# Four parts instead of three: the token split of an accumulating feed-forward product

**Profiler page.** How to read it: one execution, slowest core, us unless ns; L and a number is a source line. 1 busy time by engine, 2 the same in 40 slices (tenths; PEclk the granted TensorE clock), 3 DMA queues, 4 the chain that set the end, 5 groups by cost and what they waited for, 6 DMA issues and landing times. The chain is left out here.

```text
span 2999.9 us, 38692 instructions
## 1 busy us (share of the span) xinstructions
PE 2743.0 (91%) x15429; PEld 2524.5 (84%) x15429; DVE 1435.2 (48%) x2224; ACT 490.3 (16%) x710; POOL 713.0 (24%) x398
## 2 busy tenths in 40 slices
PE   8998766788988999999999999879999999999995
PEld 8998534445568999999999988879899999999983
DVE  4999145556634643333333337753643333333335
ACT  3121132223320310000000002130410000000003
POOL 3440120000012232322222322322232223322210
PEclk9997876999999999999999999989999999999998
DMA  4114820000021111111111111101011111111101
GB/s 156 57 36 151 199 99 1 0 1 1 1 102 36 36 43 42 42 42 48 42 42 42 42 35 29 49 29 43 29 47 44 42 42 42 42 44 47 42 7 60
DMA packets 79926, 145.01 MB, mean 48 GB/s; under 512 B 26398, under 2 KB 50206, under 8 KB 79390
## 3 DMA queue, kind: packets, MB, share of 16 engines
q1 hardware_dynamic: 55662, 125.49, 13.0%
q10 hardware_dynamic: 22640, 14.16, 1.6%
q0 software_dynamic: 1536, 4.20, 0.5%
HBM read 134.88 MB, written 13.07 MB: 49 GB/s over the span
## 5 line engine op out<-in xcount | busy, mean ns | idle before, releaser
L597 PE MATMUL PS<-XH,WH 128*128 128x364 f32 x3048 | 681.4, 332 | 50.5 <-DVE XL L1372 14.3
L544 POOL CAST WH<-RAW 128x1024 fp32r<-128x1024 f32 x177 | 208.6, 1179 | 1985.7 <-PE PS L597 1313.1
L597 PE MATMUL PS<-XL,WH 128*128 128x364 f32 x3048 | 677.5, 331 | 0.0
L597 PE MATMUL PS<-XH,WL 128*128 128x364 f32 x3048 | 677.3, 331 | 0.0
L597 PEld LDWEIGHTS PS<-XH,WH 128*128 128x128 f32 x3048 | 535.6, 190 | 52.8 <-issue 27.8
L597 PEld LDWEIGHTS PS<-XL,WH 128*128 128x128 f32 x3048 | 535.0, 190 | 0.0
L597 PEld LDWEIGHTS PS<-XH,WL 128*128 128x128 f32 x3048 | 534.3, 189 | 0.0
L546 POOL TENSOR_TENSOR WL<-RAW,WH 128x1024 fp32r<-128x1024 f32 x177 | 466.9, 2638 | 14.2
L578 PE MATMUL PS<-HH,WH 128*128 128x364 f32 x1056 | 354.1, 335 | 29.3 <-DVE Y L1825 15.1
L1825 DVE TENSOR_TENSOR Y<-Y,PS 128x364 f32<-128x364 f32 x480 | 254.1, 533 | 230.8 <-PE PS L583 225.8
L583 PE MATMUL PS<-HL,WH 128*128 128x364 f32 x1056 | 348.2, 330 | 0.0
(11 more groups left out here) (277 smaller groups left out, 2460.7 us busy)
## 6 DMA issues: line engine op xcount, KB each, us to landing
RAW<-wst SPq DMA_DIRECT2D x174, 512.0 KB, 3.3
XRAW<-xT SPq DMA_DIRECT2D x8, 546.0 KB, 10.6
Y<-xT SPq DMA_DIRECT2D x8, 546.0 KB, 7.0
yT<-Y ACTq DMA_DIRECT2D x3, 1456.0 KB, 9.7
PG<-cache SPq DMA_DIRECT2D x64, 64.0 KB, 2.2
PG<-cache ACTq DMA_DIRECT2D x64, 64.0 KB, 2.2
KVP<-cache POOLq DMA_DIRECT2D x32, 128.0 KB, 5.0
KVP<-cache SPq DMA_DIRECT2D x32, 128.0 KB, 3.7
```

Of the source, the lines that this page charges most:

```text
L544: pool.tensor_copy(WH[:, s, :], RAW[:, s, :]).then_inc(hi_done, 1)
L597: mm = pe.matmul(PS[:, 3 * bank_set + c, 0:CH], w, x[:, k, c * CH:(c + 1) * CH], start=(q == 0 and w is hi and x is XH), stop=(q == len(ks ...
```

**Old kernel.**

| what | value |
|---|---|
| median of 3 runs | 3002.04 us (2997.66 to 3003.87) |
| span of the profiled execution | 2999.9 us |
| PE (matmul) busy | 2743.0 us, 91% |
| PEld (weight load) busy | 2524.5 us, 84% |
| DVE (VectorE) busy | 1435.2 us, 48% |
| POOL (GpSimd) busy | 713.0 us, 24% |
| ACT (ScalarE) busy | 490.3 us, 16% |
| matmuls of `second` on HH and HL (L578, L582, L583) | 3 x 1056, 354.1 + 348.0 + 348.2 us |
| VectorE's adding sums (L1825) | 480, 254.1 us, 533 ns each |

**Reference program.**

```python
def _swiglu(x, w1, w3, w2):
    return (jax.nn.silu(x @ w1) * (x @ w3)) @ w2
...
x = _layer_norm(ALPHA * x + _swiglu(x, p['w1'][l], p['w3'][l], p['w2'][l]), p['ln2_g'][l], p['ln2_b'][l])
```

**Change tried.** In all rounds but the last of a layer, `second` on TensorE and `sums` on VectorE take the 1092 tokens in parts of 272, 272, 272 and 276 instead of three of 364. The order of the parts, the two banks and the place of HT behind six sums stay. The last round keeps its three parts. The counts of the semaphores follow: a round has 16 parts per bank instead of 12.

```diff
+Y_AT = (0, 272, 544, 816, TP)
+YN = len(Y_AT) - 1
+Y_STEP = KT * YN // 2
+Y_LAYER = Y_STEP * (FG - 1) + KT * NCH // 2
...
                     order = [(m, c) for c in range(NCH) for m in range(KT)] if last else \
-                        [(m, c) for m in range(KT) for c in range(NCH)]
+                        [(m, c) for m in range(KT) for c in range(YN)]
+                    edge = [c * CH for c in range(NCH + 1)] if last else Y_AT
...
-                        pe.wait_ge(y_free[e % 2], it * 12 + (e // 2 - 12 + 1 + 12 * FG * layer))
+                        pe.wait_ge(y_free[e % 2], it * Y_STEP + (e // 2 - Y_STEP + 1 + Y_LAYER * layer))
                         for q in range(2):
-                            mm = passes(PS[:, 6 + e % 2, 0:CH], weight((s + q) % RING, m * P),
-                                        (HH[:, q, c * CH:(c + 1) * CH], HL[:, q, c * CH:(c + 1) * CH]),
+                            mm = passes(PS[:, 6 + e % 2, 0:edge[c + 1] - edge[c]], weight((s + q) % RING, m * P),
+                                        (HH[:, q, edge[c]:edge[c + 1]], HL[:, q, edge[c]:edge[c + 1]]),
                                         q == 0, q == 1)
...
-                        y = Y[:, m, c * CH:(c + 1) * CH]
-                        acc = PS[:, 6 + e % 2, 0:CH]
-                        dve.wait_ge(y_full[e % 2], it * 12 + (e // 2 - 12 + 1 + 12 * pairs_done[0]))
+                        y = Y[:, m, edge[c]:edge[c + 1]]
+                        acc = PS[:, 6 + e % 2, 0:edge[c + 1] - edge[c]]
+                        dve.wait_ge(y_full[e % 2], it * Y_STEP + (e // 2 - Y_STEP + 1 + Y_LAYER * (pairs_done[0] // FG)))
```

More of the change, by code:

```diff
@@ L1281, in pair @@
                     if not first_pair:
-                        act.wait_ge(y_full[1], it * 12 + 12 * ht_base[0])
+                        act.wait_ge(y_full[1], it * Y_STEP + Y_LAYER * (ht_base[0] // FG))
                     act.activation(HH[:, q, :], HT[:, q, :], ACT.Copy).then_inc(hh_done[q], 1)
@@ L1828, in sums @@
                             for q in range(2):
-                                dve.wait_ge(y_free[q], 1 + 12 * (FG - 1 + pairs_done[0]) + (KT // 2) * (c + 1))
+                                dve.wait_ge(y_free[q], 1 + Y_STEP * (FG - 1) + Y_LAYER * (pairs_done[0] // FG) + (KT // 2) * (c + 1))
                             dve.sem_inc(ln_in, 1)
@@ L1851, in ffn @@
                 with dve.Fori(2, FG) as it:
-                    dve.wait_ge(y_free[0], it * 12 + (1 - 12 + 12 * pairs_done[0]))
-                    dve.wait_ge(y_free[1], it * 12 + (1 - 12 + 12 * pairs_done[0]))
+                    dve.wait_ge(y_free[0], it * Y_STEP + (1 - Y_STEP + Y_LAYER * (pairs_done[0] // FG)))
+                    dve.wait_ge(y_free[1], it * Y_STEP + (1 - Y_STEP + Y_LAYER * (pairs_done[0] // FG)))
                     step(it, False)
                 for q in range(2):
-                    dve.wait_ge(y_free[q], 1 + 12 * (FG - 1 + pairs_done[0]))
+                    dve.wait_ge(y_free[q], 1 + Y_STEP * (FG - 1) + Y_LAYER * (pairs_done[0] // FG))
                 L = 2 * (pairs_done[0] // FG) + 2
```

**Predicted.** The prediction took TensorE to bound the second feed-forward product: 3002 us before, plus 13 us for more matmuls and 13 us for longer waits on VectorE's sums, gave 3028 us, range 3014 to 3039 us.

**After the run.** Slower: a run takes 0.88% more time than it did.

| | before | after |
|---|---|---|
| median | 3001.95 us (2997.66 to 3003.87, 4 runs) | 3028.42 us (3026.45 to 3028.81, 4 runs) |
| ratio | | 1.0088, 95% interval 1.0074 to 1.0101 |
| span of the profiled execution | 2999.9 us | 3027.1 us |

Four lines of the page after: busy us, mean ns, and behind the bar the idle time of the engine ahead of them. The page puts the parts of 272, 276 and (in the last round) 364 into one group.

A forecast was written before the change was run, and what follows sets the result against it.

The forecast's parts named there:

- TensorE sets the pace in this product: Second feed-forward product: TensorE, busy 23.34 of 24 us, is the path; the weight queue and VectorE have time over.
- the waits at the round's start and behind HT grow: TensorE's two waits a round for VectorE's sums grow by 0.35 and 0.25 to 0.3 us, 12 to 13 us in all.
- a matmul has a fixed 0.0135 us: TensorE's matmuls in a round: 0.0135 us each beyond their columns, so 48 more cost 0.65 us, 13 us in all.
- the ring: Two banks between TensorE's parts and VectorE's sums; covering less, they lengthen two waits a round, 12 to 13 us in all.
- The way to a time that is not slower: Matmul time proportional to columns, VectorE's shorter sums offsetting two banks' lesser cover: 3003 us; chances faster 0.02, within 0.2% 0.06.

**Why the prediction was right in its total, and two of its terms were not.**

The kernel became 26.5 us slower because the two PSUM banks come back from VectorE too late for the shorter parts: in the starts of the matmuls, waits for them make up 25.2 of the 30.5 us that the twenty rounds lost, and the larger number of matmuls 5.3 us. 12.7 us are the growth of two large waits a round, where VectorE is held up by an evacuation of A or by the gated product HT; 12.5 us are small waits at the other parts, which the kernel before did not have.

With VectorE adding only 32 columns of a part (the rest left out) and the matmuls unchanged, four parts took 3001.9 us instead of 3028.4, and the small waits vanished. But three parts with that sum took 2981.7 us instead of 3001.9: with equal sums 20.2 us of the loss remain. So the length of the sum accounts for the small waits only; the large ones it shortens with three parts as well, and they differ because two short parts cover less of what holds VectorE up.

**That TensorE sets the pace in this product, so every wait lands on the end: right.** The granted clock was 1.00 in the rounds read before and after. With HT moved behind the sums, a wait of about 1 us a round vanished and the kernel with four parts went from 3028.4 to 3009.8 us. Three parts with the same edit went from 3001.9 to 2980.4 us (1.00 us a round saved with four parts, 0.83 with three), so HT is not the main part of the loss: without the wait for it four parts are 29.4 us slower than three.

**That the waits at the round's start and behind HT grow because two short parts cover less time: right, and in size.** 0.35 and 0.25 to 0.3 us a round were forecast, 12 to 13 us in all; 0.38 and 0.25 us were measured, 12.7 us. Subtracting the shorter sum (0.437 us estimated, 0.44 us measured) from the loss of cover was the right sum: with both sums cut to 32 columns there is nothing to subtract, and the two waits differed by 0.47 and 0.48 us, the whole loss of cover (12 matmuls, 1.98 us against 1.50). The waits themselves were read 0.1 us short (0.25 and 0.72 us; with the late second matmul 0.37 and 0.83), which their growth does not feel.

**That a matmul has a fixed 0.0135 us, so 48 more cost 0.65 us a round and 13 us in all: mis-sized.** The step that failed is "if a column takes one tick of 2.4 GHz". Within a part the starts are on average 0.1653 us apart at 364 columns and 0.1249 us at 272, so 92 columns are worth 0.0404 us, 0.44 ns each, and not 0.417; that leaves 0.0055 us fixed. Without waits four parts of an output tile took 3.01 us and three 2.98 us: 0.27 us a round, 5.3 us. The Trainium skill, page "TensorE: Matmul & The Clock Gate", section "Back-to-back issue gap", writes the isolated spacing of a matmul of N columns at the full clock as N / 2.4 + 2.5 ns. Estimates from it are 154 and 116 ns, less than this trace's 165 and 125; its fixed part would make an estimated 0.12 us a round of 48 more matmuls, against the measured 0.27.

**That the ring matters at two places only: the missing term.** The prediction looked where the trace before already waited. There the trip of a bank, from the last matmul into it until the sum has emptied it, fitted: 0.37 us from the last matmul's start to the sum and 0.53 us of sum, 0.90 in all, within the 1.16 us until the bank's next part (one part of 0.99 us and the last matmul of 0.17); 0.26 us were left. With 272 columns the trip is 0.33 + 0.44 = 0.77 us and the room 0.75 + 0.125 = 0.88 us, which leaves 0.11 us.

That is too little for the weight load of the next part. In the trace after, it starts 0.05 to 0.07 us behind the end of the sum that frees the bank, and the less of a start it has on its matmul, the more of it shows: 0.12 us ahead, the part lost nothing; 0.07 us ahead, 0.02 to 0.03 us; 0.04 us ahead, 0.05 us (means over the twenty rounds). That is 0.022 us on average for each of a round's 28 parts (of 32) away from the two large waits, late in a round about 0.05 us for every second part and next to nothing for the others; 0.62 us a round, 12.5 us. With the short sum the bank came free 0.36 us ahead, and these parts went from 0.776 to 0.754 us: it was the late bank and not the start of a part. A third bank was not tried.

So one term was 8 us too high, one of 12.5 us was left out, and about 4 us of the rounds' 30.5 us did not show in the medians' 26.5. That the forecast of 3028 us came so close to the measured 3028.4 is luck, these cancelling; its direction, its mechanism of the two large waits and half its sum were sound.

**The way to a time that is not slower** (matmul time in proportion to columns, shorter sums making up for the thinner ring) was half true: the time of a matmul is close to proportional, but the sum shrank by 0.1 us only, while the cover of a part fell by 0.24 us (0.99 to 0.75).

**What to carry to other kernels.**

Before cutting the parts of a double-buffered PSUM accumulation finer, set the trip of a bank (from its last matmul to the evacuation, the evacuation, and the time ahead of the next part in which the weights load) against one part and one matmul (here 0.33 + 0.44 + 0.17 us against 0.88): the evacuation has a fixed share that does not shrink with the part (0.53 to 0.44 us for 364 to 272 columns), the part shrinks almost in proportion. Where the engine that evacuates does longer work between two sums, what counts is the time that two parts cover; here a sum of 32 columns took more off those waits with three parts (1.04 us a round) than with four (0.73). Look at the stretches that do not wait yet, too, and ask how much room they have. Small waits at the starts of parts may stand in no row of waits or idle time, so compare the distances of matmul starts over a whole part.

**What the runs showed of the hardware that was not expected.**

- A bank that came free 0.11 us ahead of its part cost that part 0.05 us, 0.14 us ahead about 0.025 us and 0.17 us ahead next to nothing, because the weight load started only 0.05 to 0.07 us behind the end of the sum (trace after). The waits of the trace after summed to 28.0 us against 15.1 before, while the starts of the matmuls show 25 us more waiting.
- A float32 matmul with split operands cost 0.44 ns per column between 272 and 364 columns at a granted clock of 1.00, with only some 0.0055 us fixed, and new weights with every matmul.
- A sum of 32 columns took 0.19 us, of 272 columns 0.44 and of 364 columns 0.53 us: at 32 columns most of it is fixed.
